# Down projection over its own split of the tokens; pool states and FFN conv weights held for one layer

**Profile.** One profiled execution on the slowest core, in us unless ns is written; L12 is line 12 of the kernel. 1 busy time (PEld: TensorE's weight loads), 2 busy tenths in 40 slices (PEclk: granted clock), 3 DMA queues, 4 the chain that ended last, 5 costly groups with the idle time before them and its releaser, 6 DMA issues.

```text
span 2751.5 us, 52066 instructions; the slowest of 8 cores (2737.0 to 2751.5 us)
## 1 busy us (share of the span) xinstructions
PE 2674.6 (97%) x18220; PEld 1697.0 (62%) x18220; DVE 1712.2 (62%) x3590; ACT 966.9 (35%) x2069; POOL 790.7 (29%) x923
## 2 busy tenths in 40 slices
PE   6999999999999999999999999999999999999995
PEld 3655665666666666666565566566666666666663
DVE  0375457667667756765725754766775676667556
ACT  1565046440133033103646740654303311330236
POOL 2121055105201600340733011720250044005226
PEclk9999999999999999999999999999999999999997
DMA  9612813544543443353383256343454435434433
GB/s 153 122 32 47 212 34 67 104 86 72 91 77 63 88 82 66 67 91 71 62 231 57 45 138 131 62 75 66 80 94 76 74 63 97 74 60 81 83 61 129
DMA packets 79756, 238.13 MB, mean 87 GB/s; under 512 B 9308, under 2 KB 23908, under 8 KB 78948
## 3 DMA queue, kind: packets, MB, share of 16 engines
q0 software_dynamic: 61136, 190.24, 39.7%
q1 hardware_dynamic: 18356, 44.47, 4.8%
HBM read 406.04 MB, written 21.30 MB: 155 GB/s over the span
## 4 chain that ended last, share of the span: by engine, by line
PE 91%; issue 2%; DVE 2%; ACT 2%; POOL 1%; DMA 1%; DVEq 0%; POOLq 0%; ACTq 0%
PE ps L907 57%; PE ps L1005 12%; PE ps L964 8%; PE ps L943 4%; PE ps L952 4%; PE ps L922 1%; PE ps L1041 1%; DMA X<-xg 1%; PE ps L1022 1%; PE ps L887 1%; PE ps L1066 1%; ACT X L1251 0%; PE ps L1072 0%; POOL H L1750 0%; PE ps L1118 0%
## 5 line engine op out<-in xcount | busy, mean ns | idle before, releaser
L907 PE MATMUL ps<-X,slab 128*128 128x386 bf16 (+3 forms) x10752 | 1648.5, 314 | 5.7 <-DVE scr L1546 2.7
L907 PEld LDWEIGHTS ps<-X,slab 128*128 128x128 bf16 x10752 | 1035.3, 97 | 601.3 <-issue 27.4
L1189 ACT ACTIVATE scr<-ps,fcw_s 128x384 f32<-128x384 f32 (+1 forms) x528 | 291.2, 553 | 930.0 <-PE ps L907 929.5
L1543 DVE SCALAR_TENSOR_TENSOR scr<-ps,fcw_s,scr 128x384 f32<-128x384 f32 (+1 forms) x528 | 307.7, 583 | 302.7 <-ACT scr L1189 300.3
L1546 DVE SCALAR_TENSOR_TENSOR scr<-ps,fcw_s,scr 128x384 f32<-128x384 f32 (+1 forms) x528 | 309.1, 585 | 55.6 <-DVE scr L1543 0.9
L1512 DVE TENSOR_TENSOR xT<-xT,ps 128x768 f32<-128x768 f32 x288 | 267.7, 951 | 68.0 <-PE ps L1005 59.1
L964 PE MATMUL ps<-H,slab 128*128 128x296 bf16 (+1 forms) x1920 | 273.1, 299 | 0.0
L1672 POOL DMA_DIRECT2D slab<-w_up x88 | 47.9, 544 | 725.2 <-PE ps L907 676.4
L964 PEld LDWEIGHTS ps<-H,slab 128*128 128x128 bf16 x1920 | 185.9, 98 | 78.8 <-issue 4.2
L1553 DVE TENSOR_TENSOR H<-scr 128x384 bf16<-128x384 f32 (+1 forms) x264 | 160.7, 609 | 92.0 <-ACT scr L1207 63.6
L1224 ACT ACTIVATE scr<-xT 128x384 bf16<-128x384 f32 (+1 forms) x192 | 93.9, 495 | 211.1 <-DVE xT L1430 85.5
(11 more groups left out here) (208 smaller groups left out, 2383.2 us busy)
## 6 DMA issues: line engine op xcount, KB each, us to landing
slab<-w_up POOLq DMA_DIRECT2D x176, 512.0 KB, 7.0
slab<-w_dn POOLq DMA_DIRECT2D x96, 384.0 KB, 5.8
slab<-w_in POOLq DMA_DIRECT2D x56, 512.0 KB, 9.5
slab<-w_o POOLq DMA_DIRECT2D x32, 512.0 KB, 8.4
xT<-xr SPq DMA_DIRECT2D x16, 532.0 KB, 14.2
xT<-spill SPq DMA_DIRECT2D x16, 532.0 KB, 14.1
slab<-w_dl POOLq DMA_DIRECT2D x16, 512.0 KB, 6.9
spill<-xT SPq DMA_DIRECT2D x2, 3072.0 KB, 19.9
```

Of the source, the lines that this page charges most:

```text
L907: mm = e.matmul(PSB[s.bank][:, 0:n], lhsT=core.weights(s.slab, k, s.mcol * 128, 128), rhs=core.X(k, s.lo, s.hi), start=(k == 0), stop=(k = ...
L1189: e.activation(out=M.scr[s.buf][:, 0:m], in_=PSB[s.bank][:, 0:m], func=AF.Copy, scale=core.fcw(l, PR0[s.b] + s.j + s.t * NPAIR, 0)).then_i ...
L1543: e.scalar_tensor_tensor(out=cvt[:, 0:m], in0=ps[:, 1:1 + m], scalar=core.fcw(l, tix, 1), in1=cvt[:, 0:m], op0=ALU.mult, op1=ALU.add).then ...
```

**Old kernel.**

| quantity | value |
|---|---|
| times of three runs, us | 2750.68, 3121.32, 3213.0 |
| profiled execution, us | 2753.02 |
| its span, slowest core (6), us | 2751.5 |
| spans of all cores, us | 2737.0 to 2751.5 |
| PE busy | 2674.6 us, 97% |
| DVE busy | 1712.2 us, 62% |
| POOL busy | 790.7 us, 29% |
| PE share of the chain that ended last | 91% |
| one combination into xT (DVE, 768 elements) | 951 ns, 288 of them |
| one weight sum W1 (DVE, 1536 elements) | 1.17 us |

**Computes.**

```python
z = x @ w_in                                   # 2048 -> 3584
q, k, v, gb, gc, h, pin = split(z)
a  = sliding_window_attention(q, k, v)         # window 128, 16 heads, sinks, T5 bias
c  = gb * dwconv3(gc * h)                      # 512 channels
pm = pool_mix(pin)                             # trailing means over 2/4/8/16, 512 channels
x  = LN(alpha * x + concat(a, c, pm) @ w_o)
up = dwconv3(x @ w_up)                         # 2048 -> 2 * 5632
g, val = split(up)
f  = (silu(g) * val) @ w_down                  # 5632 -> 2048
x  = LN(alpha * x + f)
```

**Modification.** The down projection of the first three batches gets a token split of its own, DN. On an even core it is two groups of 464 columns and a rest of 132; on an odd core two of 500 and a rest of 128 in layer 0, and two of 500 with no rest in layer 1. The first two are the pair of the seven products. The up projection, the last batch and the layer norms keep the three groups GRP. SHIFT goes from 36 to 32: each even core has four tokens fewer, each odd core four more, so GRP is 384, 384, 292 on even cores and 384 (256), 372, 372 on odd ones. The steps on H wait for its third group. The pool states, the pool ratios and the FFN conv weights are loaded for each layer, the first two into space that lies over xT. `spans` pairs neighbouring bounds.

```diff
 SEQ = 2048
-SHIFT = 36
+SHIFT = 32
 NMS = (1024 + SHIFT, 1024 - SHIFT)
...
     if half:
-        g0 = [(128, 512), (512, 882), (882, nt)]
+        g0 = [(128, 512), (512, 884), (884, nt)]
         g1 = [(256, 512)] + g0[1:]
-        return Geo(h, nm, h + nm, nt, 128, 0, [g0, g1], g0 + [(0, 128)], [[(0, 512)] + g0[1:], g0], (1, 2), 0)
+        d1 = (256, (256 + nt) // 2, nt)
+        d0 = (128, 128 + d1[1] - d1[0], 128 + 2 * (d1[1] - d1[0]), nt)
+        return Geo(h, nm, h + nm, nt, 128, 0, [g0, g1], g0 + [(0, 128)], [[(0, 512)] + g0[1:], g0], [spans(d0), spans(d1)])
     g = [(256, 640), (640, 1024), (1024, nt)]
-    return Geo(h, nm, h + nm, nt, 256, 128, [g, g], g, [g, g], (0, 1), 2)
+    d = spans((256, 720, 1184, nt))
+    return Geo(h, nm, h + nm, nt, 256, 128, [g, g], g, [g, g], [d, d])
 
...
 XGW = [max(g.GRP[0][i][1] - g.GRP[0][i][0] for g in GEO) for i in range(3)] + [128]
+DNW = max(g.DN[l][0][1] - g.DN[l][0][0] for g in GEO for l in range(2))
 NSLOT = 4
...
 OUTW = 384
-SCW = 420
+SCW = 416
 
...
                     weight_sums(l, b, i + 1, ["W3"])
-        for bank, last in ((2, "dg1"), (3, "dg2"), (1, "off2"), (0, "dg2"), (4, "dg3"), (5, "dg3"), (6, "dg4")):
+        for bank, last in ((2, "dg2"), (3, "dg2"), (1, "off2"), (0, "dg2"), (4, "dg3"), (5, "dg3"), (6, "dg4")):
             bank_free[bank] = (K.vev, (last, l, b, i))
-        gi = geo.REST
-        lo, hi = GRP[l][gi]
-        for mi, bank in ((0, 7), (1, 0)):
-            m = 2 * i + mi
-            key = ("dn", l, b, m, gi)
-            step("dn", key=key, slab=sl, mcol=mi, lo=lo, hi=hi, bank=bank, free=bank_free.get(bank), l=l, b=b, t=m, gi=gi)
-            bank_free[bank] = (K.vev, key)
-            slab_done[sl.slot] = (K.tile, key)
-            tick()
+        for lo, hi in DN[l][2:]:
+            for mi, bank in ((0, 7), (1, 0)):
+                m = 2 * i + mi
+                key = ("dn", l, b, m)
+                step("dn", key=key, slab=sl, mcol=mi, lo=lo, hi=hi, bank=bank, free=bank_free.get(bank), l=l, b=b, t=m)
+                bank_free[bank] = (K.vev, key)
+        slab_done[sl.slot] = (K.tile, key)
+        tick()
+        tick()
         release()
...
             if b < 3:
-                if half:
+                if len(DN[l]) == 2:
                     step("ssum", l=l, b=b)
...
     def pair(self, l):
-        return [self.geo.GRP[l][gi] for gi in self.geo.PAIR]
+        return self.geo.DN[l][0:2]
 
...
                 w.wait_ge(*s.free)
-            if s.gi == 2:
+            if s.kind == "dn" or s.gi == 2:
                 w.wait_ge(K.vev, ("sffn", l, b))
...
                 w.wait_ge(*core.slab_ready(s.slab, i))
-                w.wait_ge(K.vev, ("h", l, b, i, s.gi))
+                w.wait_ge(K.vev, ("h", l, b, i, 2 if s.kind == "dn" else s.gi))
                 mm = e.matmul(PSB[s.bank][:, 0:n], lhsT=core.weights(s.slab, i, s.mcol * 128, 128), rhs=core.H(c, s.lo, s.hi),
...
                 w.wait_ge(*s.free)
-            if half:
+            if len(core.geo.DN[l]) == 2:
                 w.wait_ge(K.vev, ("ssum", l, b))
...
             m = min(s.hi, NP) - s.lo - 2
-            w.wait_ge(K.fcw, 0)
+            w.wait_ge(K.fcw, l)
             w.wait_ge(K.tile, s.key)
...
         elif s.kind == "pre":
-            lo, hi = core.geo.GRP[l][s.gi]
+            lo, hi = core.geo.DN[l][s.gi]
             xt = core.xT(s.j, lo, hi)
             w.wait_ge(K.vev, "lna")
-            w.wait_ge(K.aln, ("aff", l, 0, s.gi, s.j))
+            w.wait_ge(K.aln, ("aff", l, 0, 2, s.j))
             e.activation(out=xt, in_=xt, func=AF.Identity, scale=core.lna(l, s.j, 0),
...
             pst = O.pst[:, g, 15:75].rearrange("p (s r) -> p s r", r=15)
-            sv = M.stp[:, l, g, :].rearrange("p (s r) -> p s r", r=15)
+            sv = O.stp[:, g, :].rearrange("p (s r) -> p s r", r=15)
             ws = M.small[:, 72 + 4 * (g % 2):76 + 4 * (g % 2)]
             wsz = 2 << g
-            w.wait_ge(K.stp, 0)
+            w.wait_ge(K.stp, l)
             w.wait_ge(K.vev, ("ph", l, g, s.gi))
...
             w.wait_ge(K.tile, s.key)
-            w.wait_ge(K.vev, ("dn", l, 2, s.t, s.gi) if s.gi == geo.REST else ("dg4", l, 2, s.t // 2))
+            for _ in geo.DN[l][2:]:
+                w.wait_ge(K.vev, ("dn", l, 2, s.t))
+            w.wait_ge(K.vev, ("dg4", l, 2, s.t // 2))
             xt = core.xT(s.t, s.lo, s.hi)
...
                 e.dma_start(out=M.stc[:, :, :, :], in_=d.s_conv).then_inc(*K.stc.did(0))
-                e.dma_start(out=M.stp[:, :, :, :], in_=d.s_pool).then_inc(*K.stp.did(0))
+            e.dma_start(out=O.prat[:, :], in_=d.prat).then_inc(*K.prat.did(l))
+            e.dma_start(out=O.stp[:, :, :], in_=d.s_pool[:, l]).then_inc(*K.stp.did(l))
             e.dma_start(out=O.G[:, 8:16, :], in_=d.gtab[:, 8:16, :]).then_inc(*K.g[1].did(l))
...
                 e.dma_start(out=M.lnp[:, :, :], in_=d.lnp).then_inc(*K.lnp.did(0))
-                e.dma_start(out=M.fcw[:, :, :], in_=d.ffn_cw).then_inc(*K.fcw.did(0))
+            e.dma_start(out=M.fcw[:, :, :], in_=d.ffn_cw[l]).then_inc(*K.fcw.did(l))
         elif s.kind == "k" and s.buf is not None:
...
             ident_f=sb("ident_f", [128, 128]), ident_b=sb("ident_b", [128, 128], BF16),
-            oned_b=sb("oned_b", [128, 128], BF16), oned_f=sb("oned_f", [128, 128]), eps=sb("eps_t", [128, 2]),
+            oned_b=sb("oned_b", [128, 32], BF16), oned_f=sb("oned_f", [128, 128]), eps=sb("eps_t", [128, 2]),
             lnp=sb("lnp_s", [128, NCH, 8]), lna=sb("lna_s", [128, NCH, 8]), cw=sb("cw_s", [128, 4, 6]),
-            fcw=sb("fcw_s", [128, NFT, 6]), psc=sb("psc_s", [128, 4, 2]), pw=sb("pw_s", [128, 8, 128], BF16),
-            sk=sb("sk_s", [128, 2, 16]), nsk=sb("nsk_s", [128, 2, 16]), skd=sb("skd_s", [64, 4]), prat=sb("prat_s", [128, 64]),
-            stc=sb("stc", [128, 2, 4, 8]), stp=sb("stp", [128, 2, 4, 60]), stf=sb("stf", [128, NFT, 8]),
+            fcw=sb("fcw_s", [128, NFT, 3]), psc=sb("psc_s", [128, 4, 2]), pw=sb("pw_s", [128, 8, 128], BF16),
+            sk=sb("sk_s", [128, 2, 16]), nsk=sb("nsk_s", [128, 2, 16]), skd=sb("skd_s", [64, 4]),
+            stc=sb("stc", [128, 2, 4, 8]), stf=sb("stf", [128, NFT, 8]),
             fst=[sb(f"fst{i}", [128, 24, 6]) for i in range(2)], cst=sb("cst", [128, 4, 10]), small=sb("small", [128, 96]),
-            rden=sb("rden", [128, 512]), rstd=sb("rstd", [128, 2, 384]), TS=sb("tsum", [128, 3, KB, 384], BF16),
+            rden=sb("rden", [128, 512]), rstd=sb("rstd", [128, 2, 384]), TS=sb("tsum", [128, 3, KB, DNW], BF16),
             PS=PS, PSB=[PS[:, i, :] for i in range(8)])
```

More of the change, by code:

```diff
@@ L36, with spans @@
          [8, 9, 10, 11, 0, 1, 2, 3, 4, 5, 6, 7], [12, 13, 14, 15, 8, 9, 10, 11]]
-Geo = collections.namedtuple("Geo", "H NM NP NT BASE XB GRP XLD KG PAIR REST")
+Geo = collections.namedtuple("Geo", "H NM NP NT BASE XB GRP XLD KG DN")
+def spans(at):
+    return list(zip(at, at[1:]))
 def geometry(half):
@@ L120 @@
 Mem = collections.namedtuple(
-    "Mem", "xT X H slab scr ident_f ident_b oned_b oned_f eps lnp lna cw fcw psc pw sk nsk skd prat stc stp stf fst cst small rden rstd TS PS PSB")
-Over = collections.namedtuple("Over", "G V K P PT S kcT veff dtab kmask onerow V0 dP dPT scra pst scra0")
+    "Mem", "xT X H slab scr ident_f ident_b oned_b oned_f eps lnp lna cw fcw psc pw sk nsk skd stc stf fst cst small rden rstd TS PS PSB")
+Over = collections.namedtuple("Over", "G V K P PT S kcT veff dtab kmask onerow V0 dP dPT scra pst stp prat scra0")
 Slab = collections.namedtuple("Slab", "n slot half ncol")
@@ L176, in overlay @@
     kcT, veff, dtab = put([NS, 2, 128], BF16), put([NS, 256], BF16), put([128])
-    kmask, onerow, V0 = put([256], BF16), put([128], BF16), put([11, 256], BF16)
+    kmask, onerow, V0 = put([256], BF16), put([128], BF16), put([10, 256], BF16)
     dP, dPT = put([128], BF16), put([64], BF16)
@@ L180, in overlay @@
     scra = [put([SCW]) for _ in range(NOV)]
-    pst = put([4, 75])
-    return Over(G, V, Kt, Pt, PTt, St, kcT, veff, dtab, kmask, onerow, V0, dP, dPT, scra, pst, scra0)
+    pst, stp, prat = put([4, 75]), put([4, 60]), put([64])
+    return Over(G, V, Kt, Pt, PTt, St, kcT, veff, dtab, kmask, onerow, V0, dP, dPT, scra, pst, stp, prat, scra0)
 def make_plan(half, K, slabs, scra0):
     geo = GEO[half]
-    H, NP, NT, BASE, GRP, KG = geo.H, geo.NP, geo.NT, geo.BASE, geo.GRP, geo.KG
+    H, NP, NT, BASE, GRP, KG, DN = geo.H, geo.NP, geo.NT, geo.BASE, geo.GRP, geo.KG, geo.DN
     LB = (NT - 1) // 128
@@ L713, in layer @@
                     for c in range(2 * (p - jj), 2 * (p - jj) + 2):
-                        for gi in geo.PAIR:
+                        for gi in range(2):
                             step("pre", l=l, j=c, gi=gi)
@@ L834, in fcw @@
     def fcw(self, l, tix, k):
-        return self.M.fcw[:, tix, l * 3 + k:l * 3 + k + 1]
+        return self.M.fcw[:, tix, k:k + 1]
     def ln(self, l, c, which):
@@ L982, in tensor_program @@
```

(21 more changed lines are left out.)

**Predicted.** TensorE bounds: slowest even core's 2751.5 us, with 12 us saved to 2 lost in the down projection and 7.5 saved elsewhere, gives 2732 to 2746; odd core 7 comes to 2739 to 2746. Forecast 2743 us, range 2733 to 2754.

**After the run.** New time over old: 0.997, so close to no change.

The kernel after takes 2744.3 us, the median of 8 runs, against 2753.82 us before; the ratio is 0.997 with a 95% interval of 0.9958 to 0.9981. (In some executions of every kernel the cores of one die, or of both, ran at a lower clock and the time was longer, 3213 us in one case; the ratios, their intervals and the spans by kind of core leave those out, the medians of the times do not.) The profiled execution took 2744.98 us.

What follows compares the result with a forecast made beforehand.

Steps and rivals of the forecast that it cites:

- The cost line of a matmul, 0.418 ns a column and 2 ns: Down projection on TensorE: a matmul costs 0.418 ns a column plus 2 ns, so 42 products of 464 columns take 8.23 us.
- Short rest matmuls may cost 67.5 ns: Down projection, even cores: 24 rest matmuls take 1.37 to 1.66 us, the block 9.60 to 9.89; 12 us saved to 2 lost.
- the forecast 8 to 15: Down projection, odd cores: blocks of 10.19 to 10.48 us in layer 0 and 8.86 in layer 1 save 8 to 15 us.
- Four columns less in 4480 other matmuls are 7.5 us for the even cores: Matmuls outside the down projection, even cores: four tokens fewer take four columns from each of 4480, saving 7.5 us.
- The odd cores end last, at 2739 to 2746 us: Whole span: core 7, at 2746.6 us before, comes to 2739 to 2746, so odd cores may now end last.
- VectorE as a new wait: Down projection with 1000-element combinations: VectorE comes near 8.3 us of an 8.86 us block, so TensorE might wait for a bank.
- The slower case: Down projection: TensorE waits 0.5 us for a bank in each of 48 blocks, giving 2768 us; over 2% slower had chance 0.02.

**Why the prediction was right, and where a term was off.**

**The outcome.** 2743 us were forecast with no change beyond 2%; 2744.3 were measured, 0.3% faster. The main cause is that TensorE streams fewer columns in the down projection. On an even core a block went from 42 matmuls of 384 columns and 24 of 296 to 42 of 464 and 24 of 132, 576 columns fewer of 23232, since the seven products that take the place of eight now cover more of the tokens, and from 9.85 to 9.60 us. With the new token split alone the kernel took 2743.15 us, 0.35% under the kernel before, while the per-layer loads alone gave 2752.62 us (ratio 0.9996, nothing) and the moved tokens alone 2757 to 2760 us.

**The cost line of a matmul, 0.418 ns a column and 2 ns: right.** The forecast took 8.23 us for the 42 products of 464 columns; the trace shows 8.23. A product of 500 columns cost 211 ns in the 8.87 us block of the odd cores' layer 1, forecast 8.86.

**Short rest matmuls may cost 67.5 ns: this step failed.** The rest matmuls are the 24 of a block that stream the third token group. The forecast took a run of eight 128-column transposes in the attention, 67.5 ns each, as the upper bound for rest matmuls of 132 and 128 columns and put its time near the middle of the two bounds. A transpose is no measure of them. They take 57.5 and 56 ns, on the straight line, and with a rest of 60 columns only 27.5 ns each. So the even block is 9.60 us, the lower end of what was forecast, and 12 us are saved over 48 blocks. The odd blocks are 10.22 us in layer 0 and 8.87 in layer 1, which saves 14 us, near the upper end of the forecast 8 to 15. The Trainium skill (TensorE: Matmul & The Clock Gate, section Back-to-back issue gap) gives a sustained spacing of about 81 ns at 128 columns with a weight load for each matmul, and N/2.4 + 2.5 ns for the isolated gap; here, with a weight load for each matmul, the trace follows the second at 56 ns and disagrees with the first, and for this kernel the measurement decides.

**Four columns less in 4480 other matmuls are 7.5 us for the even cores: mis-sized.** Four tokens fewer were to give the even cores 7.5 us there and 1.9 us in the rest matmuls, 9.4 us in all; measured were 4.0 (2739.0 us with the tokens unmoved, 2735.0 with them moved). The columns did pay, but the move also changed the row length of the two large tensors from 1124 to 1128 elements, and GpSimd's additions of 384 fp32 columns for the layer norm went from 933 to 1001 ns on average. TensorE waits for those sums, 7.1 us on core 6 instead of 3.2 with the tokens unmoved. With the running sum placed 8 bytes further the additions took 866 ns, the waits 1.9 us, and the same four tokens were worth 9.3 us.

**The odd cores end last, at 2739 to 2746 us: right, and partly by luck.** They end last in all eight executions; the slowest one's span has a median of 2742.3 us. The odd cores paid 8.0 us for four more tokens, where the forecast's 7.5 us and the wider pair make 9.2. But these 8.0 are not columns alone: GpSimd's additions slowed down there as well (841 to 976 ns) and TensorE's waits for them rose from 2.0 to some 4.8 us. With fast additions the same tokens cost 2.3 us in the medians, or about 6 by an estimate that takes out the time lost to the clock, worked out from the recorded spans and granted clocks (23.8 us a core with the tokens unmoved, 19.7 with them moved). So the moved tokens bought nothing for the kernel: they turned slowest cores at 2741.1 us (even) into slowest cores at 2742.3 us (odd).

**VectorE as a new wait: rightly held to be unlikely as a wait in every block, and there in a small form that the sum left out.** In a block of 8.87 us VectorE works 8.34 us and PE does not wait in the steady run. The slower case, 0.5 us of waiting in each of 48 blocks and 2768 us in all, did not come; its sum also took all 48 blocks as that short, where only the 24 of an odd core's layer 1 are. PE waits where the batch ends, because the next matmuls need a bank that the last evictions still hold: 0.48 us at a batch of layer 0 on an even core, 1.4 us over three batches, and 3.0 us over the six batches of an odd core. With the even cores' pair at 500 columns their wait grew from 0.48 to 1.39 us. On the odd cores, which end last, these 3.0 us use up about what the short matmuls saved beyond the middle of the forecast. That these two misses cancel is luck, and one reason why the forecast came out so near.

**What to carry to other kernels.**

Where TensorE is busy throughout, count the columns times the measured cost of one, for every kind of core separately, and look for the waits at the seams between stages, where larger evictions come due. If work is moved between cores, compare what each kind gained: here the new groups were as fast with the old share of tokens (2743.15 us) as with four tokens moved (2744.3 us). A change of a row length is a change of every address: read the durations of the same instruction before and after, also on engines that seem idle for two thirds of the time.

**What was not expected of the hardware.**

- A GpSimd addition of two fp32 operands in SBUF took 1001 ns for 384 columns when both addresses agreed modulo 16 bytes and 866 ns when they were 8 bytes apart (976 and 845 ns for 372 columns). Both kinds stood in one kernel, and an offset of 8 bytes turned one into the other. The Trainium skill (GPSIMD Engine Reference, section 3.1 Elementwise — side-by-side cycle accounting) has 4497 ns for such an addition of 2048 elements, by estimate 2.2 ns an element. The fast kind agrees with it at 2.26 ns (866 / 384); the slow kind takes 2.6 (1001 / 384). Other distances than 0 and 8 bytes, and why the addresses matter, were not tried.
- Matmuls with a weight load each ran at 27.5 ns with 60 columns, although each weight load is recorded with 97 ns (24 of them in 0.92 us): they overlap one another.
- The granted clock falls to half on single cores at the layer boundary, and not on others that do the same work. Core 5 and then core 7 of the kernel before (stretch, its length, busy us and number of instructions of PE, PEld, DVE, ACT and POOL, granted clock, DMA share, GB/s):

```profile
1460.00:1490.00 30.00, 28.05 (x173) 16.42 (x171) 7.53 (x17) 14.66 (x27) 7.23 (x10) 1.00 0.68 215
1490.00:1520.00 30.00, 30.00 (x233) 22.43 (x230) 0.83 (x6) 6.28 (x17) 8.10 (x20) 1.00 0.95 224
```

```profile
1460.00:1490.00 30.00, 28.06 (x162) 16.09 (x161) 7.66 (x18) 14.28 (x27) 7.32 (x11) 0.94 0.69 208
1490.00:1520.00 30.00, 24.86 (x160) 15.98 (x159) 0.62 (x6) 4.52 (x12) 4.57 (x10) 0.89 0.92 210
```

  A clock of 0.94 or 0.89 is a mean of the two levels: core 7 stood at half (1.2 GHz) from 1477.7 to 1481.2 us, after a run of TensorE waits of 0.27 us each that core 5 had as well, and from 1505.0 to 1511.9 us, which began within a TensorE wait of 5.14 us. From the third batch's start to the first of layer 1 core 5 took 817.2 us and core 7 827.1, a difference as large as the whole change. Half clock stood for 6.8 us of that on core 5 and for 17.1 us on core 7, which is 5.1 us by estimate (half of the difference), and the rest is the wait for ScalarE. Single executions of single cores can't carry a verdict of this size; the medians over cores and executions can, down to about 1 us.
